# A two-layer transformer trunk: the tokens of a stage boundary worked in two sections instead of one

## What was changed

At every norm but the first, the last output pair is worked in two sections: latents of both units first, then the context of both (at norm 5, which has latents alone, two halves of 256 tokens). The norm is made section by section: its sums and its spread for the first section stand between the products of the second. The first pair of the next stage (or the first projection of attention) takes the first section's products, with the second section's sums and spread among them, and then the second section's. Pooling works all it can on latents before context, its band matrices lie in another buffer, and the pooling bias, which VectorE added to `xT`, is added by ScalarE. Norm 0 has its operations by section too. The semaphores of the norm come in two sets.

Core of the diff (constants, semaphores and bank tables left out; the removed lines are those of the functions printed above):

```diff
+                for m in range(1, DC - 2):
+                    gp.wait_ge(sq_ready, sq_before(i) + m + 1)
+                    add(i, m - 1, slice(0, n), (sqa if m > 1 else sq[:, 0, :])[:, 0:n], sq[:, m % 2, 0:n])
+                for s_ in range(2):
+                    r = seg(i, s_)
+                    gp.wait_ge(sq_ready, sq_before(i) + DC - 1 + 2 * s_)
+                    add(i, DC - 3 + s_, r, sqa[:, r], sq[:, 0, r])
+                    if i == 1 and s_ == 0:
+                        build_windows()
+                    if i == 1 and s_ == 1:
+                        finish_bands()
+                    inv_rms_tokens(i, s_)
...
+            def square_tail(i, s_, ch):
+                act.wait_ge(sqa_step, adds_before(i) + DC - 3)
+                r = seg(i, s_)
+                act.activation(sq[:, ch, r], xT[:, DC - 2 + ch, r], ACT.Square).then_inc(sq_ready, 1)
+            def tail_act(i):
+                for ch in range(2):
+                    act.wait_ge(tail_add, 2 * TAILS.index(i) + ch + 1)
+                    square_tail(i, 0, ch)
+                if i == 1:
+                    scale_windows()
+                next_hi(i, 0)
+                act.wait_ge(psum_used[0], tail_pair(i) + 2)
+                square_tail(i, 1, 0)
+            def tail_rest(i):
+                next_hi(i, 1)
+                act.wait_ge(psum_used[1], tail_pair(i) + 2)
+                square_tail(i, 1, 1)
+            def next_hi(i, ch):
+                if i == 4:
+                    if ch == 0:
+                        act.wait_ge(aw_ready, 48)
+                    act.wait_ge(unit_done[ch], PAIR_WO + 1)
+                    half_w_hi(ch)
+                else:
+                    split_hi(ch, tail_pair(i) + 1, DC)
...
+                for s_ in range(2):
+                    for j in range(DC):
+                        norm_hi(i, s_, j)
+                        if s_ == 0 and j == 1 and i in TAILS:
+                            tail_rest(i)
+            def norm_hi(i, s_, j):
+                r, sh = seg(i, s_), 3 * NORM_K[i] * DC + j
+                act.wait_ge(xn_ready[s_], DC * i + j + 1)
+                act.activation(h_hi[:, j, r], xn[:, j % 2, r], ACT.Identity,
+                               bias=mod[:, mod_seg(i, s_), sh:sh + 1]).then_inc(hhi_ready[s_], 1)
+            def scale_windows():
                 for g, w in enumerate(WINDOWS):
...
+                def chunks(s_, j0):
+                    for j in (j0, j0 + 1):
+                        norm_hi(1, s_, j)
+                        act.activation(xT[:, j, SEG[s_]], xT[:, j, SEG[s_]], ACT.Identity,
+                                       bias=pbia[:, s_, j:j + 1]).then_inc(bias_ready[s_], 1)
+                chunks(0, 0)
+                tail_rest(1)
+                chunks(0, 2)
+                take_u(0, 0)
+                chunks(0, 4)
+                take_u(1, 0)
+                chunks(0, 6)
+                take_u(2, 0)
+                pool_squares(0, 0)
+                chunks(1, 0)
+                take_u(3, 0)
+                pool_squares(1, 0)
+                chunks(1, 2)
+                take_u(0, 1)
+                pool_squares(2, 0)
+                chunks(1, 4)
+                take_u(1, 1)
+                pool_squares(3, 0)
+                chunks(1, 6)
...
+            def chunk_seg(i_, ch, s_, j, k, x_hi, x_lo):
+                hi, lo = wslot(w_hi, ch, k), wslot(w_lo, ch, k)
+                for i, (w, r) in enumerate(((hi, x_hi), (hi, x_lo), (lo, x_hi))):
+                    last = pe.matmul(tail_bank(i_, ch, s_), w[:, j, :], r[:, j, seg(i_, s_)], start=(j == 0 and i == 0),
+                                     stop=(j == k - 1 and i == 2))
+                return last
+            def tail_pe(i):
+                pair = tail_pair(i)
+                k, x_hi, x_lo = (FP, a_hi, a_lo) if i < 5 else (DC, h_hi, h_lo)
+                for ch in range(2):
+                    pe.wait_ge(split_ready[ch], pair + 2)
+                    pe.wait_ge(psum_used[ch], pair + 1)
+                    for j in range(k):
+                        last = chunk_seg(i, ch, 0, j, k, x_hi, x_lo)
+                    last.then_inc(tail_lat, 1)
+                sums_most(i, 0)
+                for j in range(k):
+                    if j == k // 2 - 1:
+                        sums_last(i, 0)
+                    last = chunk_seg(i, 0, 1, j, k, x_hi, x_lo)
+                last.then_inc(unit_done[0], 1)
+                spread(i, 0)
+                for j in range(k):
+                    last = chunk_seg(i, 1, 1, j, k, x_hi, x_lo)
+                last.then_inc(unit_done[1], 1)
+            def first_unit(i, b, late_ctx):
+                for ch in range(2):
+                    pe.wait_ge(split_ready[ch], b + 2)
+                    pe.wait_ge(psum_used[ch], b + 1)
+                    for j in range(4):
+                        pe.wait_ge(h_ready[0], DC * i + j + 1)
+                        chunk_seg(i, ch, 0, j, DC, h_hi, h_lo)
+                if late_ctx:
+                    sums_most(i, 1)
+                    sums_last(i, 1)
+                for j in range(4, DC):
+                    pe.wait_ge(h_ready[0], DC * i + j + 1)
+                    for ch in range(2):
+                        chunk_seg(i, ch, 0, j, DC, h_hi, h_lo)
+                    if late_ctx and j == DC - 2:
+                        spread(i, 1)
+                for j in range(DC):
+                    pe.wait_ge(h_ready[1], DC * i + j + 1)
+                    for ch in range(2):
+                        last = chunk_seg(i, ch, 1, j, DC, h_hi, h_lo)
+                        if j == DC - 1:
+                            last.then_inc(unit_done[ch], 1)
...
+            def pool_pe():
+                for ch in range(2):
+                    pe.wait_ge(split_ready[ch], PAIR_POOL + 2)
+                mix_in(0, 0)
+                pe.wait_ge(psum_used[0], PAIR_POOL + 1)
+                mix_in(1, 0)
+                sums_most(1, 1)
+                sums_last(1, 1)
+                pe.wait_ge(band_ready, 3)
+                pe.wait_ge(psum_used[1], PAIR_POOL + 1)
+                mix_out(0, 0)
+                mix_in(2, 0)
+                mix_out(1, 0)
+                spread(1, 1)
+                mix_in(3, 0)
+                mix_out(2, 0)
+                mix_in(0, 1)
+                mix_out(3, 0)
+                mix_in(1, 1)
+                mix_out(0, 1)
+                mix_in(2, 1)
+                sums_most(POOL_NORM, 0)
+                mix_out(1, 1)
+                sums_last(POOL_NORM, 0)
+                mix_in(3, 1)
+                mix_out(2, 1)
+                spread(POOL_NORM, 0)
+                mix_out(3, 1)
...
+                def tokens(s_, j):
+                    pe.wait_ge(h_ready[s_], 4 * DC + j + 1)
+                    for t in range(*tiles(4, s_)):
                         at = 0 if t < QT else DV
                         for i, (x_, w_) in enumerate(((h_hi, 1), (h_hi, 2), (h_lo, 1))):
                             last = pe.matmul(FIRST_BANK[t][:, at:3 * DV], x_[:, j, t * P:(t + 1) * P], aw[w_][:, j, at:],
                                              start=(j == 0 and i == 0), stop=(j == DC - 1 and i == 2))
                         if j == DC - 1:
                             last.then_inc(qkv_done, 1)
+                for j in range(DC):
+                    if j % (DC // 2) == 0:
+                        pe.wait_ge(aw_split, 1 + j // (DC // 2))
+                    tokens(0, j)
+                    if j == DC // 2 - 1:
+                        sums_most(4, 1)
+                        sums_last(4, 1)
+                    if j == DC - 3:
+                        spread(4, 1)
+                for ch in range(2):
+                    pe.wait_ge(psum_used[ch], PAIR_WO + 1)
+                for j in range(DC):
+                    tokens(1, j)
...
+            def tail_chunk(i, s_, ch):
+                n, pair, r, m = TAILS.index(i), tail_pair(i), seg(i, s_), DC - 2 + ch
+                gk, gs = (0, 2, 0, 1)[n], mod_seg(i, s_)
+                if s_ == 0:
+                    dve.wait_ge(tail_lat, 2 * n + ch + 1)
+                else:
+                    dve.wait_ge(unit_done[ch], pair + 2)
+                dve.scalar_tensor_tensor(xT[:, m, r], tail_bank(i, ch, s_), gate[:, gk, gs, m:m + 1], xT[:, m, r], ALU.mult,
+                                         ALU.add).then_inc(tail_add if s_ == 0 else psum_used[ch], 1)
+            def tail_dve(i, next_lo):
+                for ch in range(2):
+                    tail_chunk(i, 0, ch)
+                norm_rms(i, 0)
+                tail_chunk(i, 1, 0)
+                norm_seg(i, 0, {0: lambda: next_lo(0), 1: lambda: tail_chunk(i, 1, 1), 2: lambda: next_lo(1),
+                                3: lambda: norm_rms(i, 1)})
...
+            def pool_dve():
+                for ch in range(2):
+                    tail_chunk(1, 0, ch)
+                norm_rms(1, 0)
+                tail_chunk(1, 1, 0)
```

(100 more changed lines are left out.)

299 lines of the change are left out of this document (138 added, 161 removed).

## What the kernel has to compute

```python
def modulate(x, g, shift, scale):
    return rms_norm(x, g) * (1 + scale) + shift

def ffn_half_step(xs, md, k, g, w_in, w_out):
    h = modulate(xs, g, md[3 * k], md[3 * k + 1])
    gate, up = jnp.split(h @ w_in, 2, axis=-1)          # 1024 -> 2 x 2816
    return xs + 0.5 * md[3 * k + 2] * ((jax.nn.silu(gate) * up) @ w_out)

def pool_mix(h, w, b, scale):      # windows 2, 4, 8, 16, one for each group of 256 features
    ...
    d = (mean - hf).astype(h.dtype)
    y = jnp.einsum('bngi,gio->bngo', d, w) + b
    return y.reshape(h.shape) * scale

for each layer:
    x = ffn_half_step(x, ..., 0);  x = x + gate * mixer(modulate(x));  x = ffn_half_step(x, ..., 2)
```

## The kernel as it stood

| what | value |
|---|---|
| time, median of 3 runs | 2664.94 us (2664.41 to 2672.38) |
| the profiled execution | 2666.64 us, span 2664.8 us |
| TensorE matmul busy | 2545.0 us (96%) |
| VectorE busy | 1408.2 us (53%) |
| ScalarE busy | 806.3 us (30%) |
| GpSimd busy | 443.7 us (17%) |
| TensorE's share of the chain that ended last | 90% |
| mean granted TensorE clock, of full speed | 0.964 |

### One profiled run, no edit

The page is one execution under the profiler, slowest core; times in us unless marked ns, Lnnn a source line. Parts: engine busy times, 40 slices in busy tenths (PEclk is TensorE's granted clock), DMA queues, the critical chain, the costliest instruction groups (busy, mean ns, idle before and its releaser), DMA issues.

```text
span 2664.8 us, 39171 instructions
## 1 busy us (share of the span) xinstructions
PE 2545.0 (96%) x14811; PEld 2223.8 (83%) x14811; DVE 1408.2 (53%) x2100; ACT 806.3 (30%) x1154; POOL 443.7 (17%) x510
## 2 busy tenths in 40 slices
PE   7999999998899999999899999999699998899999
PEld 6788888887788888888788888888689986788887
DVE  6788766223678857872422222222677775433332
ACT  1333223212433323331222112211355553342221
POOL 1011111002211111110100000001387761000000
PEclk6899999998899999999899999999799998899999
DMA  6355443221054544542022212222101101233332
GB/s 227 97 153 156 138 129 99 63 76 43 17 153 144 161 119 142 144 132 69 24 70 63 73 53 63 63 70 56 48 25 47 47 16 55 70 96 97 92 103 86
DMA packets 363018, 238.51 MB, mean 90 GB/s; under 512 B 6769, under 2 KB 361682, under 8 KB 362962
## 3 DMA queue, kind: packets, MB, share of 16 engines
q1 hardware_dynamic: 361120, 237.00, 30.4%
q10 hardware_dynamic: 1842, 0.77, 0.1%
HBM read 235.65 MB, written 2.10 MB: 89 GB/s over the span
## 4 chain that ended last, share of the span: by engine, by line
PE 90%; DVE 3%; issue 2%; ACT 1%; POOL 1%; DMA 1%; SPq 0%; POOLq 0%; ACTq 0%; DVEq 0%
PE pu L894 77%; PE pv L1049 5%; PE pu L1086 1%; PE pu L1067 1%; PE pv L1077 1%; DMA first_own<-in_ada_w 1%; PE pu L1169 1%; PE pv L918 1%; PE pu L1035 1%; POOL sqa L494 1%; PE pv L1011 1%; PE pv L1000 1%; DVE mx L1439 0%; DVE a L1458 0%; DVE first_acc L1550 0%
## 5 line engine op out<-in xcount | busy, mean ns | idle before, releaser
L894 PE MATMUL pu<-h_hi,w_hi 128*128 128x512 f32 x2512 | 705.6, 349 | 23.4 <-DVE h_lo L1377 12.8
L894 PE MATMUL pu<-h_hi,w_lo 128*128 128x512 f32 x2512 | 702.6, 348 | 0.0
L894 PE MATMUL pu<-h_lo,w_hi 128*128 128x512 f32 x2512 | 701.3, 347 | 0.0
L1264 DVE TENSOR_TENSOR w_lo<-w_raw,w_hi 128x1024 fp32r<-128x1024 f32 (+1 forms) x250 | 356.3, 1426 | 402.7 <-ACT w_hi L618 394.2
L618 ACT ACTIVATE w_hi<-w_raw 128x1024 fp32r<-128x1024 f32 (+1 forms) x250 | 284.3, 1140 | 734.6 <-PE pu L894 716.5
L894 PEld LDWEIGHTS pu<-h_hi,w_hi 128*128 128x128 f32 x2512 | 401.9, 190 | 89.5 <-issue 18.9
L894 PEld LDWEIGHTS pu<-h_hi,w_lo 128*128 128x128 f32 x2512 | 401.0, 189 | 61.9
L894 PEld LDWEIGHTS pu<-h_lo,w_hi 128*128 128x128 f32 x2512 | 400.5, 190 | 62.3
L1281 DVE SCALAR_TENSOR_TENSOR ada_acc<-ada_raw,cs,ada_acc 128x384 f32<-128x384 f32 x588 | 337.3, 616 | 10.7 <-DVE ada_acc L1281 1.8
L894 PE MATMUL pu<-a_hi,w_hi 128*128 128x512 f32 x1232 | 339.2, 345 | 0.6
L894 PE MATMUL pu<-a_hi,w_lo 128*128 128x512 f32 x1232 | 338.4, 344 | 0.0
(11 more groups left out here) (177 smaller groups left out, 2468.0 us busy)
## 6 DMA issues: line engine op xcount, KB each, us to landing
w_raw<-in_ffn_w_in SPq DMA_DIRECT2D x176, 512.0 KB, 3.8
ada_raw<-in_ada_w SPq DMA_DIRECT2D x84, 768.0 KB, 4.6
w_raw<-in_ffn_w_out SPq DMA_DIRECT2D x64, 704.0 KB, 4.6
w_raw<-in_diff_w_qkv SPq DMA_DIRECT2D x24, 512.0 KB, 5.4
first_h<-in_ada_w SPq DMA_DIRECT2D x4, 1536.0 KB, 19.4
w_raw<-in_diff_w_o SPq DMA_DIRECT2D x8, 512.0 KB, 3.8
first_own<-in_ada_w SPq DMA_DIRECT2D x2, 1536.0 KB, 19.3
xstage<-in_x SPq DMA_DIRECT2D x4, 512.0 KB, 5.8
```

Source lines behind the costliest of these rows:

```text
L894: last = pe.matmul(banks(ch, s_), w[:, j, :], r[:, SEG[s_]], start=(j == 0 and i == 0), stop=(j == k - 1 and i == 2))
L1264: dve.tensor_tensor(w_lo[:, ch, 0:k * P], w_raw[:, ch, 0:k * P], w_hi[:, ch, 0:k * P].bitcast(F32), ALU.subtract).then_inc(split_ready[ch], 1)
```

## Forecast, written ahead of the run

TensorE, busy 96% of the span, was taken to set the time, with VectorE pacing each stage's first pair. Gains of 10 (norm 3) + 8.5 (attention) + 8 (norm 5) + 20 (pooling) - 1 = 45.5 us gave 2619 us, range 2603 to 2642.

## Measured

Run time stayed within half a per cent, down by 0.25%.

The changed kernel takes 2661.18 us (median of 20 runs, 2656.94 to 2665.34) against 2667.85 us for the kernel before (median of 20 runs). The ratio is 0.9975, with a 95% interval of 0.9969 to 0.9982: faster by 6.7 us, where 46 us had been forecast. The profiled execution has a span of 2661.5 us, 3.3 us under the one of before.

A forecast was written before the change was run, and what follows sets the result against it.

The forecast's parts named there:

- The long gaps of TensorE at the boundaries: Five stage boundaries lasting 83.5 us in all, TensorE busy in 40.9 us of them, to be filled with products.
- 8.5 were forecast: At attention: 5 of 14 us gained at the boundary and another 3 to 4 of a 14.4 us wait.
- the wait for the first head's queries and keys: Behind attention's first projection, a 14.4 us wait for normed queries and keys, to shrink by 3 to 4 us.
- The step that failed: First pair of each stage becomes VectorE-paced: 18 us for 8 chunks plus 3 to 4 us of weight splits.
- waits in these in-order queues: ScalarE's and VectorE's queues, waiting for context's last products amid the latents' norm, starve TensorE into the low clock; slower: 0.04.
- Norm 5 (attention to the last FFN): Boundary from attention to the last FFN: about 8 of 13 us gained.
- Pooling, forecast 20 us shorter: At the two ends of pooling: 20 of 39 us gained, not more.
- the reason given for its limit: In pooling, ScalarE gets the bias beside high parts, copies and squares, so its in-order queue paces; gain limited to 20 us.
- The term for small losses: Weight loads for 256-token products and norm 0 by sections may cost 1 us.
- The forecast's other way out: TensorE at low clock through all first pairs and pooling; five 17 us pairs at half clock, 2685 us; slower: 0.04.
- the 45.5 us gained: Predicted total gain over all boundaries: 10 + 8.5 + 8 + 20 - 1 us.

The follow-up runs named there:

- the four variants: Changed kernel with, singly: VectorE taking context's sums later (0.9913), TensorE making them earlier (0.989), pooling bias back on VectorE (0.9989), GpSimd's band subtraction cut to 12 columns (0.9953).
- another variant: Pooling bias moved back from ScalarE to VectorE, behind each chunk's low part, all else as in the changed kernel: 2667.34 us, ratio 0.9989.

## Review

### Why the forecast had the direction right and the size wrong

The forecast was 2619 us, with 2603 to 2642 as its range; the kernel took 2661.18 us, faster as forecast, but by 6.7 us instead of 46.

**Where it held.** The long gaps of TensorE at the boundaries did vanish. At the boundary between the second and the third FFN TensorE had stood between the last output product and the next FFN's first for 17.3 us, busy only with small sums and spreads; in the changed kernel 0.3 us lie there. At attention 7.3 us were gained where 8.5 were forecast, though split otherwise: 6.7 us came ahead of the wait for the first head's queries and keys (5 were forecast), and that wait itself fell by 0.6 us, from 14.4 to 13.8, not by 3 to 4.

**The step that failed, and the main cause.** The forecast took the first pairs behind each boundary to be VectorE-paced, and then counted only VectorE's operations (18 us for eight chunks and 3 to 4 us of weight splits), as if it worked without a pause. It didn't. VectorE's queue has the context's sums behind the fourth latent chunk, but TensorE's queue makes these sums only when both output units have had the first four chunks. VectorE stood idle 3.3 to 7.6 us at each of the five sectioned norms, 28.9 us in all, and TensorE then waited for the next chunk. At the boundary between the second and third FFN the sections cost the last output pair 3.5 us, the first pair took 27.5 instead of 18.4 us, and the wait for the second pair's weights grew by 2.2 us; that ate all but about 2 of the 17.0 us. The forecast did name waits in these in-order queues, but for the context's last products, and only as the way in which the kernel might become slower through a low clock; in its sum they had no price. With nothing changed but VectorE taking up those sums behind the sixth chunk, the kernel took 2646.7 us, 0.9913 of the time of before instead of 0.9975. With nothing changed but TensorE making the same sums and their spread earlier, it took 2640.2 us, 0.989, about 23 us less than the changed kernel, 20.9 of them in the four boundary stretches. The two edits are on two different engines and shorten the same idle time: 6.16 us at the boundary between the second and third FFN became 3.27 and 3.23 us. That makes the queues' order the largest single part of the miss, 20.9 of the 33.5 us by which the four stretches fell short of the forecast; a part of it came through a better granted clock, at norm 5 (0.83 to 0.91) above all, and 1.5 us through the table loads told of below.

**Norm 5 (attention to the last FFN), forecast 8 us shorter, was 2.0 us longer.** It has the same stall (5.2 us), and here the halves of 256 tokens have costs of their own: VectorE gets through half a chunk every 0.91 us, where a whole one took 1.45 before, so 8 chunks cost by estimate 8 x (1.82 - 1.45) = 3.0 us more, and the last output pair took 13.7 us instead of 10.9, with narrower products and the first half's sums and spread now in it. With TensorE's sums and spread early this stretch was 36.1 us, 3.3 us under the one of before. The size of the halves was not tried by itself.

**Pooling, forecast 20 us shorter, was 5.5 us shorter,** and the reason given for its limit was not the one found. The forecast had ScalarE's queue pace it, for it got the bias. With the bias back on VectorE the kernel was no faster (0.9989 against 0.9975), and the pooling stretch was 2.1 us longer though ScalarE had 7.4 us less to do. It was VectorE that lost time: 7.6 and 6.7 us to the stall for the context's sums at the two norms, and 3.7 us to a weight split that took 4.90 us beside a 4.21 us subtraction on GpSimd. With that subtraction cut to 12 columns the split took 1.23 us and the kernel 2656.9 us (0.9953). Next in line is ScalarE after all: with VectorE taking up the sums two chunks later, its idle time before them fell by 9.4 us in pooling, but its wait for ScalarE's high parts rose from 4.7 to 11.4 us, and the stretch was only 3.0 us shorter.

**The term for small losses, 1 us, was too small.** Sums and spread of the first section stand inside the last output pair, three blocks of 0.95 to 1.05 us by the trace, and with the narrower products the pair took 26.6 instead of 23.1 us at the boundary between the second and third FFN. The second pair of the first FFN starts 1.9 us later, with norm 0 made by sections; it started 1.7 to 2.9 us later than before in the four variants tried too, which all keep that part. And 2.1 us came in attention (2.0 to 2.4 in the four variants), which the forecast didn't look at: the exponential for lambda was moved ahead of the third FFN. Here is ScalarE at the first softmax of the changed kernel:

```profile
1922.44 1.28 ACT L890 ACT_TABLE_LOAD   x1 [1.58 <-DVE nm L1682]
1923.74 0.90 ACT L890 ACTIVATE e<-pu,nm 128x768 f32<-128x768 f32 x1
```

and of the kernel before:

```profile
1930.75 0.90 ACT L766 ACTIVATE e<-pu,nm 128x768 f32<-128x768 f32 x1 [1.60 <-DVE nm L1441]
```

Before, the table that the lambda exponential had loaded was still in place; now the FFN's SiLU stands between them, and the load falls on the first softmax, with TensorE behind it. Measured from the transposes, that softmax starts 11.7 instead of 9.8 us later; 1.3 of these 1.9 us are the load itself. This is read from the traces; no run put the exponential back. The Trainium skill ("ScalarE: Activation LUTs", section "What ACT_TABLE_LOAD costs") gives about 1283 ns for such a load; the trace agrees, 1.28 us.

The same move has a cost at the boundary ahead of the third FFN, where two such loads, for the exponential and for SiLU again, held the first SiLU back by about 1.3 us; TensorE's wait for the second pair's weights was 4.43 us there, and 2.89 us in the kernel with the early sums, where the loads were over before the first pair was.

**The forecast's other way out, 2685 us,** did not come: over the first pair at that boundary the granted clock was 0.88 on average. Its figure doesn't follow from its own terms either. Five first pairs of 17 us at half clock add 85 us, and with the 45.5 us gained that gives about 2704 us.

**What stays open.** With TensorE's sums early the kernel gains 29 us over the one before, and 46 were forecast. Some 3 us of VectorE's wait for the sums are still there at the boundary between the second and third FFN, and pooling has 9.8 us of the 20. The two edits were not tried together, and how the low clock would stand in first pairs without any such wait was not seen. The bodies of the four FFNs, whose code is the same, took 5.7 us more than before in the changed kernel's profile, and 0.4 us more with VectorE taking up the sums later; why is open.

### What to carry to other kernels

When work of two sections is woven together, an engine that paces a stretch must not meet, in its in-order queue, an operand that another engine makes only later in its own queue: lay the two queues side by side and put each small consumer behind the point where its producer will have run. Counting the pacing engine's operations gives its best case; the wait of every operation that stands among them belongs in the sum. A small operation of 0.16 us held up 6 us here, and moving it two chunks back gave 11.6 us in the four stretches, where the whole change had given 13.0. Look then for the next engine in line: where one wait went, in pooling, another took most of its place.

### What the runs showed of the hardware that had not been expected

A VectorE subtraction of 1024 columns with both inputs in SBUF took 4.90 us while GpSimd worked a 1728-column one of 4.21 us, and 1.23 us without it: the operation on VectorE paid for nearly the whole of the other's. An add of 512 columns with a single tensor input, at that same place in another variant, took 4.08 us, and 0.48 us elsewhere.

The granted clock behind the closed gaps didn't stay full. At norm 3 TensorE was busy 5.8 of the 8 us from 1290 to 1298, at a clock of 1.00, with waits of 0.3 to 1.5 us among its products; then, though it was busy 6.1 of the next 8 us, the clock was 0.79, and 0.72 behind that, as this windows view of the kernel after shows:

```profile
1290.00:1298.00 8.00, 5.78 (x37) 4.36 (x35) 7.42 (x11) 4.09 (x6) 0.68 (x1) 1.00 0.23 66
1298.00:1306.00 8.00, 6.07 (x23) 4.91 (x23) 1.80 (x6) 0.74 (x2) 0.63 (x1) 0.79 0.22 66
1306.00:1312.00 6.00, 5.33 (x18) 4.32 (x19) 4.19 (x6) 2.15 (x3) 0.08 (x1) 0.72 0.00 0
```

So a part of each of these two stretches ran at the lower of the two levels, 1.2 instead of 2.4 GHz, with no wait in them or ahead of them that was longer than 1.8 us. Over three of the four cut stretches the clock was still higher than before: 0.88, 0.94 and 0.91, where it had been 0.81, 0.86 and 0.84; at norm 5 it was 0.83 in both. Switching ScalarE's tables twice in a row cost little beyond the loads: 0.02 us lie between the last operation and the first load, and as much between each load and its operation.
